# Gated-DeltaNet sample step on the old state, gates in the solve and the scan, and the order of the expert loads

### Which function is being tuned?

```
# gated DeltaNet, prompt: chunks of 64 tokens, after a triangular solve for u, w
def step(S, xs):                      # scan over 4 chunks
    qg_c, kd_c, u_c, w_c, qk_c, d_c = xs
    vn = u_c - w_c @ S
    o = qg_c @ S + qk_c @ vn
    S = S * d_c + kd_c.T @ vn
# sample: one token for each of 8 states
    S = S * exp(gt)
    vn = bt * (vt - kt @ S)
    S = S + outer(kt, vn)
    o = qt @ S
o = rms_norm(o, norm_w) * silu(z)
# merge: x += (sum_n sigmoid(gate_n) * (o_n @ w_branch[n])) @ w_out
# experts: gate, up = split(xe @ w_gu[e] + b_gu[e]); ((up + 1) * glu(gate)) @ w_dn[e] + b_dn[e]
```

### What does the change do?

The sample's outputs are computed from the old state: products with keys and queries together during the solve (`state_products`), with q·k added to the output as `osamp = exp(g)·(q@S) + (q·k)·vn`. The update of the sample's state moves to GpSimd (scaling, `vnx`) and in between branches 17 to 20 (`outer`, `add_outer`). The scan's products of St and of vn with the queries add up in one bank; gates 16 and 17 go to the solve's end, 18 to 21 in halves into the scan, 22 and 23 behind it. The norm is taken ahead of the transposed x. From expert 20 on, gate-up v+1 is loaded before down v. The diff, cut (bank numbers, areas, semaphore tables and waits of the same kind are left out):

```diff
     if i >= 16:
-        return bank[7 if i < 20 else i % 2], bank[2 + i % 2]
+        return bank[(7, 2)[i % 2]], bank[2 + i % 2]
...
 FIRST_ROUNDS, EARLY_ROUNDS, EXTRA_ROUNDS = 5, 9, 6
...
         sp.wait_ge(*after("passes_known", 1))
         sp.reg_load(passes, npass[0:1, 0:1])
         load_gate_up(v0 + 1, 1)
-        with sp.Fori(0, NE // 2 - 3) as e2:
+        with sp.Fori(0, 9) as e2:
             for u in range(2):
                 v, e = sp.snap(q * NE + e2 * 2 + (u + 2)), sp.snap(e2 * 2 + (u + 2))
                 load_gate_up(v, e)
                 load_down(v, e, u)
-        load_gate_up(v0 + (NE - 4), NE - 4)
-        load_down(v0 + (NE - 4), NE - 4, 0)
-        load_gate_up(v0 + (NE - 3), NE - 3)
-        load_gate_up(v0 + (NE - 2), NE - 2)
-        load_down(v0 + (NE - 3), NE - 3, 1)
+        load_gate_up(v0 + 20, 20)
+        with sp.Fori(0, NE // 2 - 11) as e2:
+            for u in range(2):
+                v, e = sp.snap(q * NE + e2 * 2 + (u + 20)), sp.snap(e2 * 2 + (u + 20))
+                load_gate_up(sp.snap(v + 1), sp.snap(e + 1))
+                load_down(v, e, u)
         load_gate_up(v0 + (NE - 1), NE - 1)
         load_down(v0 + (NE - 2), NE - 2, 0)
...
-    pool.wait_ge(S("state_ready"), 4)
-    for hh in range(2):
-        pool.dma_start(ssm_prompt[0, 0].rearrange("(h e) k v -> e k h v", e=2)[hh], St[hh * 64:hh * 64 + 64, :, :])\
-            .then_inc(S("pool_stored"), 16)
-    pool.wait_ge(*after("o_read", 1))
+    pool.wait_ge(S("kqs_ps"), NS)
+    pool.wait_ge(*after("EG_ready", 4))
+    for hp in range(4):
+        pool.tensor_tensor(sS[:, :, hp, :], sS[:, :, hp, :], EG[:, hp, NP:NT].unsqueeze(2).to_broadcast([P, 8, 64]), ALU.mult)\
+            .then_inc(S("sS_scaled"), 1)
+    pool.wait_ge(S("ov_ps"), 4)
+    pool.wait_ge(*after("vnr_read", 1))
+    for hp in range(4):
+        if hp >= 2:
+            pool.wait_ge(*after("outer_ps", hp - 1))
+        for hh in range(2):
+            h = 2 * hp + hh
+            ins = pool.tensor_tensor(vnx[hp % 2][0:8, hh, :].rearrange("p (b v) -> p b v", b=8),
+                                     ident[0:8, 0:8].unsqueeze(2).to_broadcast([8, 8, 64]),
+                                     vnr[0:8, h * 64:(h + 1) * 64].unsqueeze(1).to_broadcast([8, 8, 64]), ALU.mult)
+            if hh:
+                ins.then_inc(S("vnx_ready"), 1)
+            else:
+                link(ins)
+        if hp == 1:
+            pool.wait_ge(S("state_ready"), 4)
+            for half in range(2):
+                pool.dma_start(ssm_prompt[0, 0].rearrange("(h e) k v -> e k h v", e=2)[half], St[half * 64:half * 64 + 64, :, :])\
+                    .then_inc(S("pool_stored"), 16)
...
+    act.wait_ge(S("kqs_ps"), NS + 1)
+    act.activation(kqs, bank[6][:, 0:96], ACT.Copy).then_inc(S("kqs_ready"), 1)
...
+    gate_tanh(16)
+    gate_tanh(17)
+    act.wait_ge(*after("vnr_ps", 1))
+    act.activation(vnr[0:8, :], bank[3][0:8, :], ACT.Copy).then_inc(S("vnr_read"), 1)
+    for i in range(18, 22):
         gate_tanh(i)
+    act.wait_ge(*after("osample_ready", 1))
+    signal(act.activation(nrm[:, 8:12, NP:NT], osamp.rearrange("p (a b) -> p a b", a=4), ACT.Square), "osq_ready")
+    act.wait_ge(S("ov_ps"), 4)
+    for t in range(4):
+        if t == 2:
+            act.wait_ge(*after("o_half", 1))
+        signal(act.activation(nrm[:, 8 + t, 0:NP], bank[t // 2][:, (t % 2) * 256:(t % 2) * 256 + 256], ACT.Square), "osq_ready")
+    gate_tanh(22)
+    act.wait_ge(*after("osum_ps", 1))
+    signal(act.activation(nrm[:, 4, :], bank[0][:, 0:NT], ACT.Sqrt, bias=eps[:, :], scale=1.0 / 64), "oroot_ready")
+    gate_tanh(23)
     for m in range(KD):
         act.wait_ge(*after("xrT_ps", m + 1))
-        signal(act.activation(acc[:, m, :], bank[4 + m % 4][:, 0:NT], ACT.Copy), "xrT_ready")
-    for t in range(4):
-        act.wait_ge(*after("go_ready", t + 1))
-        signal(act.activation(nrm[:, 8 + t, :], oT[:, t, :], ACT.Square), "osq_ready")
-    act.wait_ge(*after("osum_ps", 1))
-    signal(act.activation(nrm[:, 4, :], bank[0][:, 0:NT], ACT.Sqrt, bias=eps[:, :], scale=1.0 / 64), "oroot_ready")
+        signal(act.activation(acc[:, m, :], bank[(0, 1, 7)[m % 3]][:, 0:NT], ACT.Copy), "xrT_ready")
...
-                pe.wait_ge(S("sgate_ready"), i if 12 < i < 20 else i - 1)
+                pe.wait_ge(S("sgate_ready"), i if 12 < i <= 16 else i - 1)
...
             last = mm(merge_banks(i)[0][:, 0:NT], wg[:, k, (d % 4) * P:(d % 4 + 1) * P], hT[:, k, :], k == 0, k == KD - 1)
...
     pe.wait_ge(S("qk_ready"), 8)
     gram(0)
     branch(11)
+    def state_products(b):
+        for h in range(8):
+            r = slice((h % 2) * 64, (h % 2) * 64 + 64)
+            c0 = 2 * ((h // 2) * 8 + b)
+            last = mm(bank[6][r, c0:c0 + 2], sS[r, b, h // 2, :], conv[r, h // 2:h // 2 + 5:4, NP + b])
+        last.then_inc(S("kqs_ps"), 1)
+    pe.wait_ge(*after("kk_read", 1))
+    pe.wait_ge(S("sstate_loaded"), 32)
+    for b in range(3):
+        state_products(b)
     pe.wait_ge(S("merge_step"), 12)
     gram(1)
...
     pe.wait_ge(*after("kk_read", 1))
     key_value_columns(0)
     gate_half(12, 0)
+    for b in range(3, NS):
+        state_products(b)
+    pe.wait_ge(*after("kqprod_ready", 1))
+    mm(bank[6][:, 64:96], blockones[:, :], kqprod).then_inc(S("kqs_ps"), 1)
     pe.wait_ge(*after("kk_read", 2))
     pe.wait_ge(*after("kv_tok", 4))
     key_value_columns(1)
...
             last.then_inc(S("T2_ps"), 1)
     first_product(0)
+    pe.wait_ge(*after("kqs_ready", 1))
     branch(12)
     first_product(1)
     gate_half(13, 0)
...
     first_product(5)
     branch(15)
     second_product(5)
+    merge_gate(16)
     pe.wait_ge(S("merge_step"), 16)
...
                 mm(bank[4 + a][o, hs], XT[o, a, hs], vb[o, a, hs])
-                last = mm(bank[6 + nn][r, (h // 2) * P + a * 64:(h // 2) * P + a * 64 + 64], kbG[o, a, hs], XT[o, a, hs])
+                last = mm(bank[(6, 1)[nn]][r, (h // 2) * P + a * 64:(h // 2) * P + a * 64 + 64], kbG[o, a, hs], XT[o, a, hs])
         last.then_inc(S("uw_ps"), 1)
+    merge_gate(17)
+    pe.wait_ge(*after("vnT_ready", 1))
+    for t in range(4):
+        last = tr(bank[3][0:8, t * P:(t + 1) * P], vnT[:, t, :], P)
+    last.then_inc(S("vnr_ps"), 1)
     for c in range(4):
         a, nn = c // 2, c % 2
...
             r = slice((h % 2) * 64, (h % 2) * 64 + 64)
             last = mm(bank[4 + h % 2][o, (h // 2) * 64:(h // 2) * 64 + 64], wT[r, h // 2, cs], St[r, h // 2, :])
         last.then_inc(S("wS_ps"), 1)
-        merge_gate(16 + c)
+        def out_columns(h):
+            c0 = ((h // 2) % 2) * 256 + c * 64
+            return bank[h // 4][(h % 2) * 64:(h % 2) * 64 + 64, c0:c0 + 64]
+        if c:
+            pe.wait_ge(S("ov_ps"), c)
+        for h in range(8):
+            r = slice((h % 2) * 64, (h % 2) * 64 + 64)
+            last = mm(out_columns(h), St[r, h // 2, :], conv[r, h // 2, cs], c == 0 and h % 4 < 2, False, skip_group_check=True)
+        last.then_inc(S("Sq_ps"), 1)
+        gate_half(18 + c, 0)
         pe.wait_ge(S("vn_ready"), 2 * c + 2)
         for h in range(8):
             r = slice((h % 2) * 64, (h % 2) * 64 + 64)
             hs = slice(h * 64, (h + 1) * 64)
-            oc = slice(((h // 2) % 2) * 256 + c * 64, ((h // 2) % 2) * 256 + c * 64 + 64)
-            mm(bank[h // 4][r, oc], St[r, h // 2, :], conv[r, h // 2, cs])
-            mm(bank[2 + h // 4][r, oc], vn[o, hs], qkT[o, a, hs])
             last = mm(bank[6][r, (h // 2) * 64:(h // 2) * 64 + 64], kd[o, a, hs], vn[o, hs])
         last.then_inc(S("dS_ps"), 1)
+        pe.wait_ge(S("Sq_ps"), c + 1)
+        for h in range(8):
+            hs = slice(h * 64, (h + 1) * 64)
+            last = mm(out_columns(h), vn[o, hs], qkT[o, a, hs], False, c == 3, skip_group_check=True)
+        last.then_inc(S("ov_ps"), 1)
+        gate_half(18 + c, 1)
+    merge_gate(22)
+    pe.wait_ge(*after("osq_ready", 5))
     pe.wait_ge(*after("o_read", 1))
...
     for t in range(4):
...
+        last = mm(bank[0][32 * t:32 * t + 32, 0:NT], blockones[:, 48:80], nrm[:, 8 + t, :])
+    last.then_inc(S("osum_ps"), 1)
+    merge_gate(23)
+    pe.wait_ge(*after("orec_ready", 1))
+    pe.wait_ge(*after("vnr_read", 1))
+    pe.wait_ge(S("state_ready"), 4)
+    for t in range(4):
+        mm(bank[(4, 5, 6, 3)[t]][:, 0:NT], headrow[32 * t:32 * t + 32, :], nrm[32 * t:32 * t + 32, 5, :]).then_inc(S("onorm_ps"), 1)
+    pe.wait_ge(S("xagain_loaded"), 32)
+    pe.wait_ge(S("sgate_ready"), 23)
+    for m in range(KD):
+        if m >= 3:
+            pe.wait_ge(*after("xrT_ready", m - 2))
+        for j, (c0, w) in enumerate(TOK):
+            last = tr(bank[(0, 1, 7)[m % 3]][:, c0:c0 + w], xagain[0:w, j, m * P:(m + 1) * P], w)
+        last.then_inc(S("xrT_ps"), 1)
+    pe.wait_ge(*after("og_ready", 4))
+    pe.wait_ge(S("sgate_ready"), 24)
+    pe.wait_ge(*after("xrT_ready", KD))
+    def outer(hp):
+        pe.wait_ge(*after("vnx_ready", hp + 1))
         for hh in range(2):
```

(170 more changed lines are left out.)

2 lines of the change are left out of this document (removed).

### What does the profiler show before the change?

The page is one execution under the profiler, slowest core; times in us unless marked ns, Lnnn a source line. Parts: engine busy times, 40 slices in busy tenths (PEclk is TensorE's granted clock), DMA queues, the critical chain, the costliest instruction groups (busy, mean ns, idle before and its releaser), DMA issues.

```text
span 1600.5 us, 24122 instructions
## 1 busy us (share of the span) xinstructions
PE 1494.2 (93%) x8930; PEld 742.4 (46%) x8930; DVE 531.1 (33%) x1154; ACT 244.7 (15%) x526; POOL 126.0 (8%) x235
## 2 busy tenths in 40 slices
PE   6999999998988798999999999999999999999997
PEld 5666666676877585333333333333333333333333
DVE  1287866324532323222222212222222122221223
ACT  2123553201100102110101101101101101100102
POOL 5200441320300000000000000000000000000000
PEclk9999999999998698999999999999999999999999
DMA  9544553564022444999999999999999999999992
GB/s 280 179 160 155 162 175 138 190 144 150 16 107 84 158 155 182 369 404 418 419 416 417 419 416 418 419 416 417 419 416 417 419 417 417 419 417 417 420 415 112
DMA packets 113486, 483.72 MB, mean 302 GB/s; under 512 B 16037, under 2 KB 20749, under 8 KB 80648
## 3 DMA queue, kind: packets, MB, share of 16 engines
q1 hardware_dynamic: 97744, 450.58, 70.6%
q0 software_dynamic: 9664, 27.24, 5.7%
q10 hardware_dynamic: 6016, 5.07, 1.0%
HBM read 478.86 MB, written 4.08 MB: 302 GB/s over the span
## 4 chain that ended last, share of the span: by engine, by line
PE 56%; SPq 21%; DMA 13%; DVE 5%; issue 3%; ACT 1%; ACTq 0%; DVEq 0%
PE bank L1059 53%; DMA arena<-in_w_gate_up_dram 13%; SPq L489 10%; SPq L472 9%; PE bank L1062 4%; SPq L478 2%; DVE arena L2017 1%; DVE arena L2009 0%; DMA arena<-in_x_sample_dram 0%; DVE arena L2477 0%; ACT arena L723 0%; DVE arena L2217 0%; SPq L471 0%; DVE arena L2427 0%; DVE arena L1939 0%
## 5 line engine op out<-in xcount | busy, mean ns | idle before, releaser
L1059 PE MATMUL bank<-arena 128*64 128x512 f32 (+9 forms) x7702 | 1365.5, 455 | 78.6 <-DMA arena<-in_w_gate_up_dram 37.3
L1059 PEld LDWEIGHTS bank<-arena 128*64 128x64 f32 (+6 forms) x7702 | 633.6, 155 | 719.0 <-issue 515.3
L2427 DVE TENSOR_TENSOR arena<-arena,bank 128x528 f32<-128x528 f32 x132 | 84.1, 699 | 332.5 <-PE bank L1059 332.5
L1062 PEld LDWEIGHTS bank<-ident,arena 128*128 128x128 f32 (+5 forms) x784 | 86.9, 141 | 113.8 <-issue 93.8
L1062 PE MATMUL bank<-ident,arena 128*128 128x128 f32 (+5 forms) x784 | 127.3, 285 | 13.2 <-POOLq L579 5.8
L1014 ACT ACTIVATE arena<-bank 128x512 f32<-128x512 f32 x33 | 19.7, 597 | 609.6 <-PE bank L1059 609.6
L2413 DVE TENSOR_SCALAR arena<-bank 128x512 f32<-128x512 f32 x32 | 22.1, 691 | 198.5 <-PE bank L1059 198.5
L2408 DVE COPY arena<-bank 128x264 f32<-128x264 f32 x32 | 13.8, 433 | 156.8 <-PE bank L1062 156.8
L1031 ACT ACTIVATE arena<-bank 128x512 f32<-128x512 f32 x32 | 19.1, 597 | 188.9 <-PE bank L1059 188.9
L635 POOL DMA_DIRECT2D arena<-in_cache_k_dram x64 | 34.4, 538 | 51.4 <-issue 50.2
L1059 PE MATMUL bank<-arena,ones 1*64 1x512 f32 (+2 forms) x266 | 36.1, 599 | 0.0
(11 more groups left out here) (328 smaller groups left out, 582.4 us busy)
## 6 DMA issues: line engine op xcount, KB each, us to landing
arena<-in_w_gate_up_dram SPq DMA_DIRECT2D x256, 1024.0 KB, 19.9
arena<-in_w_down_dram SPq DMA_DIRECT2D x128, 1024.0 KB, 23.2
arena<-in_w_in_dram SPq DMA_DIRECT2D x12, 2048.0 KB, 8.7
arena<-in_cache_k_dram POOLq DMA_DIRECT2D x64, 128.0 KB, 2.3
arena<-in_cache_v_dram POOLq DMA_DIRECT2D x40, 128.0 KB, 2.9
arena<-in_w_mem_kv_dram SPq DMA_DIRECT2D x2, 2048.0 KB, 8.3
arena<-in_cache_mem_k_dram POOLq DMA_DIRECT2D x8, 512.0 KB, 6.7
arena<-in_w_branch_dram SPq DMA_DIRECT2D x2, 2048.0 KB, 9.5
```

The costliest lines, as they stand in the source:

```text
L1059: return pe.matmul(out, lhsT, rhs, start=start, stop=stop, **kw)
L1062: return pe.transpose(out, in_, ident[0:m, 0:m])
L2427: ve.tensor_tensor(at, at, both(SPREAD_AT[c]), ALU.add).then_inc(S("y_added"), 1)
```

### How long did it take before?

| | |
|---|---|
| time, median of 3 | 1602.2 us (1598.67 to 1603.73) |
| the profiled execution | 1602.1 us, span 1600.5 us |
| PE busy | 1494.2 us (93%) |
| DVE busy | 531.1 us (33%) |
| ACT / POOL busy | 244.7 us (15%) / 126.0 us (8%) |
| HBM read | 478.86 MB, 302 GB/s over the span |
| chain that ended last | PE 56%, SPq (issue of loads) 21%, DMA 13%, DVE 5% |

### Faster or slower?

Change in run time: -2.3%.

| | before | after |
|---|---|---|
| time, median of five executions | 1602.2 us (1598.67 to 1603.73) | 1563.53 us (1562.38 to 1563.82) |
| ratio, after to before | | 0.9768, 95% interval 0.9749 to 0.9787 |
| span of the profiled execution | 1600.5 us | 1561.0 us |
| PE busy | 1494.2 us (93%) | 1477.4 us (95%) |
| POOL busy | 126.0 us (8%) | 138.7 us (9%) |

What follows compares the result with a forecast made beforehand. Bounds: TensorE's own order of work up to the experts, then weight transfer at 417 GB/s. Front minus 33 to 40 us and end minus 8 to 14, together about minus 48, gave 1554 us, range 1539 to 1577.

Steps and rivals of the forecast that it cites:

- The largest term: Between scan end and first branch product of the last merge: about 16 us remain of 55, minus 39 us.
- the order of the loads: At the end: with down 28 behind gate-up 29, TensorE keeps up with the weight stream, minus 8 to minus 14 us.
- the front: Everything ahead of the experts, gains less added work: net minus 33 to minus 40 us.
- The scan: In the scan's chunks: TensorE loses its waits, 1 us a chunk, minus 4 us.
- the 7 us that were set for it: Added around the solve: state products 4 us, gates 16 and 17 beyond the waits they fill 3 us.
- its end moves with it: Weight stream starts behind the router, so its end moves with the front's net of minus 33 to minus 40 us.
- late weights of expert 0: Start of experts: the later store of the sample's state holds back expert 0's loads; part of the 1610 us case.
- the 1569 us: End of the kernel before: last weight bytes land near 1569 us, 31 us before the end.
- the 2 us of the prediction: At the end, after the change: the last down product ends about 2 us behind its bytes.
- The way to the other side: In the experts: buffer waits tear 5 us stream holes in each of ten experts; 1610 us; slower given 0.04.

### Why the prediction held, and where it missed

The change took 38.7 us of 1602.2 us (ratio 0.9768, interval 0.9749 to 0.9787); predicted were 1554 us, in a range of 1539 to 1577 us. The largest term held. Of the 9.5 us between forecast and result about 6 us are the order of the loads, sized too large; the rest comes from the front, whose net came out near the forecast only because two misses met.

**Main cause: the sample's chain is gone from between scan and branches. Shown.** The prediction put the largest term, 39 us, into the 55 us between the end of the scan and the first branch product of the last merge. That stretch fell from 55.25 to 13.4 us. Leaving the sample's chain out of the kernel before (its output is then just v), with all else in place, made it 25.7 us shorter and the kernel 26 us faster (1574.05 us, ratio 0.9838). The products themselves were the smaller part: one pass of 128 records of one column took 7 us at the low clock. The same number of two-column products takes 4.1 us and now stands just ahead of the solve, in part where TensorE waited 2.4 and 2.0 us before; the scan starts only 2.4 us later, with two gates more ahead of it. The outer products now cost 2.4 us between the branches.

**The rest of that stretch.** It is 16 us by the traces: two of its four gates went ahead of it (9.3 us; at the upper clock a gate takes 3.8 us), and the norm now runs under gate 23 and the transposes (6.8 us). With gates 16 to 19 back in the scan and 20 to 22 behind it the kernel took about 4 us more (1567.23 us); with the norm behind the transposes it also took about 4 us more in the medians (1567.03 us), 6 us in the traces from the start of the solve to the end. The intervals of both ratios overlap with that of the change, so both rest on the traces. They are not independent of the first term. Behind the scan's waits of 0.97 us the granted clock stayed at 1.00 (480 to 500 us, before), but behind the wait of 4.50 us it was 0.50 from 505 to 515 us, and again from 535 to 560 us, where TensorE waited several times. The same 24 transposes took 6.63 us at a granted clock of 0.50 and 4.25 us at 1.00. The page "TensorE: Matmul & The Clock Gate" of the Trainium skill, in its Part 1, has an idle TensorE fall to 1.2 GHz and a busy one return to 2.4 GHz; by that rule work that fills a long wait also speeds up what comes behind it, and these traces agree.

**The scan: right in kind, too small in size.** The prediction gave it 4 us, 1 us a chunk, for TensorE's waits. It went from 34.0 to 24.4 us, as a chunk takes 6.1 us instead of 7.0, the first chunk no longer runs its gate at a low clock (8.58 us before), and the copies of the output that held TensorE for 4.5 us are no longer in front of the next product. These 9.6 us are read from the two traces alone: no run has the new scan by itself. The cost of the solve was also smaller than the 7 us that were set for it: 2.4 us.

**The step that was missing: 12 us given back behind the branches.** The prediction took every microsecond won up to the branches as won for the experts ("since the weight stream starts behind the router, its end moves with it"). At the start of x1 the kernel was 46.6 us ahead, at the gate-up of expert 0 only 34.4 us. GpSimd issues the loads of the router's weights and of `b_down` only when its stores have landed, and the change moved the store of the sample's state from 22 us ahead of the first branch product (537 us against 559 us) to 15 us behind it (525 us against 510 us). The store took 8.2 us, the loads 7.4 us, and TensorE waited 7.0 us for them and then worked 2.4 us longer on the 22 records behind them, at the low clock. With these loads issued ahead of that store the changed kernel took 1551.45 us (ratio 0.969, 0.9662 to 0.9718): 12 us less in the medians, and 10.6 of the 12.2 us up to the experts in the traces. The other 1.6 us stay. They lie in the products just ahead of expert 0, of which 12 records took 5.58 us with and without that store in the way, and 4.30 us in the kernel before, at a granted clock of 0.50 (590 to 600 us, after) against 0.76 (626 to 632 us, before). Why the clock is lower there is open. So the net of the front, predicted at 33 to 40 us and measured at 34.4 us, came out right by luck: two misses met, a larger gain and a loss that was not foreseen. The prediction had seen that this store moves, but named it only as a cause for late weights of expert 0.

**The order of the loads: mis-sized, as the last bytes were put too early.** Predicted were 8 to 14 us, from last bytes near 1569 us in the kernel before and a last down product that ends 2 us behind its bytes. With the order alone the kernel before was 3.8 us faster (1597.37 us, ratio 0.9976, 0.9962 to 0.9989); in the traces of the changed kernel with either order it is 4.0 us, and 5.0 us in those of the kernel before. The step that failed is the 1569 us. There the rate of the stream falls, but the last load lands at 1577.9 us, 0.6 us before the last down product started. From this landing to the end of the product were 7.7 us, so with 2 us left over only 5.7 us could be won at this end, by estimate. After the change it was 3.2 us, which nearly is the 2 us of the prediction. The loads land in the order of their issue, about 2.5 us apart, and each only with the last of 16 arrivals: for the last load of down 30 of the changed kernel 14 of them were there 6.9 us before the last. Why two arrivals lag is open. The page "DMA: Bandwidth & Descriptors" of the Trainium skill says, under "Queues, rings and completion order", that completion is not first in, first out for one issuing engine. In these traces no weight load overtook another.

**The way to the other side did not happen.** The fear was that buffers just left by TensorE would tear holes into the stream. It stayed at 415 to 421 GB/s in every full slice of the expert stage.

### What carries over to other kernels?

A short dependent chain that alternates between engines costs its waits, the copies between them and the clock of all that stands near it; here that was 26 us around two passes of 128 records, of which one took 7.0 us. When a stage moves earlier, list what now comes later relative to it: a store that had 22 us in hand became the front of a queue of loads, and 10 to 12 us of 49 went there. The fall of a stream's rate is not its end: the last load landed 10 us later here, so read the landing of the load that a product waits for. And where a buffer is only protected by a wait for all stores, ask which store really reads that memory: here the loads that waited did not overwrite the sample's state at all.

### What did the runs show of the hardware that was not expected?

The eight loads of 1 MB of down 30 and 31, in a full stream of 16 DMA engines, landed 18 to 27 us after their issue, one every 2.5 us and in the order of issue. Of the 16 arrivals of a load two lagged: for the one issued at 1505.80 us the 14th came at 1525.92 us, the last at 1532.86 us. So the rate fell from 406 to 246 GB/s at 1533 us, and the last load landed at 1542.9 us. A wait of 7.0 us of TensorE had a second price of 2.4 us, 22 records at 6.92 instead of 4.54 us, with the granted clock at 0.51 in the 10 us around it. With waits of 0.5, 3.0 and 1.5 us in front of it, a block of 80 records took 21.88 instead of 19.29 us.
